# Experts: x gathered in quarter rows and turned by VectorE in blocks of 32x32

## The diff under test

The rows are stored to `normed_rows` in their natural order of columns. Each gather of a set becomes four, one for each block of 32 slots (one expert of the quad): partition 32q + r takes quarter q of the row of slot r, 1 KB. The indices for this (4 times the row, plus q) are made once at the start of the stage: the table of rows is stored to device memory and loaded back with each block of 32 slots spread over all four blocks of partitions, and VectorE multiplies and adds. VectorE then turns each quarter in blocks of 32x32 straight into `XT`. TensorE turns x itself for the first unit only.

```diff
--- before.py
+++ after.py
@@ -3809,6 +3809,7 @@
 
     nc, a = k.nc, k.a
     k.rows_dram = nc.dram_tensor("normed_rows", (S, D), F32).ap()
+    k.slots_dram = nc.dram_tensor("slots_tokens", (P, ROUNDS * QUADS * SETS), U32).ap()
     k.expert_out = nc.dram_tensor("expert_outputs", (2 * S, D), F32).ap()
     k.gates_dram = nc.dram_tensor("chosen_gates", (2 * S, 1), F32).ap()
     with ExitStack() as st:
@@ -4011,8 +4012,7 @@
             for j in range(2 * ST):
                 t, half = divmod(j, 2)
                 act.wait_ge(s_t, j + 1)
-                act.activation(HR[:, t, :].rearrange("p (b k a) -> p b k a", b=KD, k=KD)[:, :, 4 * half:4 * half + 4, :],
-                               TURN(j).rearrange("p (k a b) -> p b k a", k=4, b=KD), ACT.Copy, scale=rstd[:, t:t + 1]).then_inc(s_ca, 1)
+                act.activation(HR[:, t, 512 * half:512 * half + 512], TURN(j), ACT.Copy, scale=rstd[:, t:t + 1]).then_inc(s_ca, 1)
             act.wait_ge(s_gn, 1)
             for t in range(ST):
                 ins = act.activation(eg[:, t, :], GL[:, t, 0:NG], ACT.Exp, bias=neg[:, t:t + 1], accum_out=gs[:, t:t + 1])
@@ -4168,9 +4168,14 @@
     with ExitStack() as st:
         sb = lambda n, shape, dt=F32: st.enter_context(nc.sbuf_tensor(n, shape, dt))
         id_now = [sb(f"ids_now{i}", [P, SETS], U32) for i in range(2)]
-        token_now = [sb(f"tokens_now{i}", [P, SETS], U32) for i in range(2)]
+        quarter_now = [sb(f"quarters_now{i}", [P, QUAD, SETS], U32) for i in range(2)]
+        quarters = to_rows(XR)[:, SETS * KD * P:SETS * KD * P + QUAD * ROUNDS * QUADS * SETS].bitcast(U32).rearrange("p (j c) -> p j c", j=QUAD)
+        quarter_of = sb("quarter_of", [P, 1])
+        quarter_rows = k.rows_dram.rearrange("s (q w) -> (s q) w", q=4)
         id_last, token_last, gate_last = sb("ids_last", [P, SETS], U32), sb("tokens_last", [P, SETS]), sb("gates_last", [P, SETS])
         XG = HR[:, 0:SETS, :]
+        XQ = lambda s, j: XG[:, s, D // 4 * j:D // 4 * j + D // 4]
+        EVERY_EIGHTH = lambda s, kk: XG[:, s, :].rearrange("p (c b) -> p b c", b=KD)[:, kk, :]
         XT = to_rows(XR)[:, 0:SETS * KD * P].rearrange("p (s k c) -> p s k c", s=SETS, k=KD)
         HE = lambda s: k.X[:, 2 * s:2 * s + 2, S:]
         HT = lambda s: HR[:, SETS, DE * s:DE * s + DE].rearrange("p (a c) -> p a c", a=2) if s < 2 else k.X[:, 6:8, S:]
@@ -4183,7 +4188,8 @@
             sem("first_half"), sem("set_done"), sem("x_turned"), sem("x_copied"), sem("silu"), sem("hidden"),
             sem("h_turned"), sem("h_copied"), sem("y_left"), sem("y_right"))
         s_xg, s_ys = k.gathered, [sem(f"scattered{i}") for i in range(SETS)]
-        s_tok, s_id, s_go, s_xr, s_xra = sem("tokens_now"), sem("ids_now"), sem("go"), sem("x_rows"), sem("x_rows_act")
+        s_tok, s_id, s_go, s_xr, s_xra = sem("quarters_now"), sem("ids_now"), sem("go"), sem("x_rows"), sem("x_rows_act")
+        s_put, s_spread, s_lane_of, s_quarters = sem("tokens_put_away"), sem("tokens_spread"), sem("quarter_of"), sem("quarters")
         s_y = [sem(f"chosen{t}") for t in range(ST)]
         s_landed, s_gd, s_gate, s_clear, s_lane, s_token, s_hot = (
             sem("rows_landed"), sem("gates_stored"), sem("gates_last"), sem("last_ids"), sem("lanes"), sem("last_token"), sem("last_hot"))
@@ -4249,15 +4255,16 @@
         @block.gpsimd
         def _(pool):
             def gather(p, u):
-                pool.wait_ge(s_xt, of(p, u, 6, 6))
+                pool.wait_ge(s_xc, of(p, u, 12, 12))
                 b = (u + 1) % 2
-                pool.tensor_copy(token_now[b][:], tokens[:, span(of(p, u, SETS, SETS), SETS)]).then_inc(s_tok, 1)
+                pool.tensor_copy(quarter_now[b][:], quarters[:, :, span(of(p, u, SETS, SETS), SETS)]).then_inc(s_tok, 1)
                 pool.wait_ge(s_tok, of(p, u, 1, 1))
                 for s in range(SETS):
-                    pool.sem_inc(s_go, 1)
-                    pool.indirect_dma_start(out=XG[:, s, :], out_offset=None, in_=k.rows_dram,
-                                            in_offset=bass.IndirectOffsetOnAxis(ap=token_now[b][:, s:s + 1], axis=0),
-                                            bounds_check=S - 1, oob_is_err=False).then_inc(s_xg[s], 16)
+                    for j in range(QUAD):
+                        pool.sem_inc(s_go, 1)
+                        pool.indirect_dma_start(out=XQ(s, j), out_offset=None, in_=quarter_rows,
+                                                in_offset=bass.IndirectOffsetOnAxis(ap=quarter_now[b][:, j, s:s + 1], axis=0),
+                                                bounds_check=4 * S - 1, oob_is_err=False).then_inc(s_xg[s], 16)
 
             def scatter(p, u):
                 for s in range(SETS):
@@ -4272,6 +4279,9 @@
                                             in_=YS[:, s, :], in_offset=None, bounds_check=2 * S - 1, oob_is_err=False).then_inc(s_ys[s], 16)
             first = last_round(pool)
             n = first + LAST
+            for q in range(4):
+                pool.memset(quarter_of[32 * q:32 * q + 32, :], float(q)).then_inc(s_lane_of, 1)
+            pool.wait_ge(s_lane_of, 4)
             pool.tensor_copy(id_last[:], ids[:, span(of(n, 1, SETS, 0), SETS)]).then_inc(s_clear, 1)
             pool.memset(gate_last[:], 0.0).then_inc(s_clear, 1)
             pool.memset(YS[:], 0.0).then_inc(s_clear, 1)
@@ -4287,6 +4297,7 @@
                 pool.indirect_dma_start(out=gate_last[:, s:s + 1], out_offset=None, in_=k.gates_dram,
                                         in_offset=bass.IndirectOffsetOnAxis(ap=id_last[:, s:s + 1], axis=0),
                                         bounds_check=2 * S - 1, oob_is_err=False).then_inc(s_gate, 16)
+            pool.wait_ge(s_quarters, 1)
             with pool.Fori(0, first + 1) as p:
                 for u in range(2):
                     gather(p, u)
@@ -4304,6 +4315,11 @@
         @block.scalar
         def _(act):
             act.sem_inc(s_ya, SETS)
+            act.dma_start(k.slots_dram, tokens[:]).then_inc(s_put, 16)
+            act.wait_ge(s_put, 16)
+            for j in range(QUAD):
+                for q in range(4):
+                    act.dma_start(quarters[32 * q:32 * q + 32, j, :], k.slots_dram[BLOCK * j:BLOCK * (j + 1), :]).then_inc(s_spread, 16)
 
             def silu(s, p, u):
                 act.wait_ge(s_set, of(p, u, 9, s + 1))
@@ -4360,10 +4376,16 @@
         def _(dve):
             dve.sem_inc(s_yb, SETS)
 
-            def x_out(i, p, u):
-                dve.wait_ge(s_xt, of(p, u, 6, i + 1))
+            def x_out(i):
+                dve.wait_ge(s_xt, i + 1)
                 s, half = i % SETS, i // SETS
-                dve.tensor_copy(XT[:, s, 4 * half:4 * half + 4, :].rearrange("p k c -> p (k c)"), C[(i + 1) % 2]).then_inc(s_xc, 1)
+                dve.tensor_copy(XT[:, s, 4 * half:4 * half + 4, :].rearrange("p k c -> p (k c)"), C[(i + 1) % 2]).then_inc(s_xc, 2)
+
+            def turn_quarters(s, p, u):
+                dve.wait_ge(s_set, of(p, u, 9, 3 + s + 1))
+                dve.wait_ge(s_xg[s], of(p, u, 64, 64 + 16))
+                for j in range(QUAD):
+                    dve.transpose(XT[:, s, :, BLOCK * j:BLOCK * (j + 1)], XQ(s, j).rearrange("p (c k) -> p k c", k=KD)).then_inc(s_xc, 1)
 
             def hidden(s, p, u):
                 dve.wait_ge(s_silu, of(p, u, SETS, s + 1))
@@ -4394,12 +4416,15 @@
                 for s in range(SETS):
                     hidden(s, p, u)
                 if not last:
-                    for i in range(6):
-                        x_out(i, p, u + 1)
+                    for s in range(SETS):
+                        turn_quarters(s, p, u)
                     for s in range(SETS):
                         rows_right(s, p, u)
             for i in range(6):
-                x_out(i, 0, 0)
+                x_out(i)
+            dve.wait_ge(s_lane_of, 4)
+            dve.wait_ge(s_spread, 256)
+            dve.tensor_scalar(quarters, quarters, 4.0, quarter_of[:], ALU.mult, ALU.add).then_inc(s_quarters, 1)
             first = last_round(dve)
             n = first + LAST
             with dve.Fori(0, first + 1) as p:
@@ -4431,11 +4456,11 @@
 
         @block.tensor
         def _(pe):
-            def turn_x(i, p, u):
+            def turn_x(i):
                 s, half = i % SETS, i // SETS
-                pe.wait_ge(s_xg[s], of(p, u, 16, 16))
+                pe.wait_ge(s_xg[s], 16)
                 for c in range(4):
-                    ins = pe.transpose(C[(i + 1) % 2][:, c * P:(c + 1) * P], XG[:, s, (4 * half + c) * P:(4 * half + c + 1) * P], k.ident[:])
+                    ins = pe.transpose(C[(i + 1) % 2][:, c * P:(c + 1) * P], EVERY_EIGHTH(s, 4 * half + c), k.ident[:])
                 ins.then_inc(s_xt, 1)
 
             def turn_rows(j):
@@ -4476,7 +4501,7 @@
                     ins.then_inc(s_first, 1)
 
             def unit(p, u, last=False):
-                pe.wait_ge(s_xc, of(p, u, 6, 6))
```

(9 more changed lines are left out.)

## The program it belongs to

```python
def hier_moe(h, w_rg, b_rg, w_re, b_re, w_gate, w_up, w_down):
    ...
    xin = h_pad[row_t].reshape(NB, MOE_BLOCK, D)

    def expert_block(args):
        xb, e = args
        return (jax.nn.silu(xb @ w_gate[e]) * (xb @ w_up[e])) @ w_down[e]

    yb = lax.map(expert_block, (xin, blk_e)).reshape(P, D)
    out = jnp.zeros((T + 1, D), jnp.float32).at[row_t].add(yb.astype(jnp.float32) * row_w[:, None])[:T]
    return out.reshape(B, S, D).astype(h.dtype)
```

## The kernel as it stood

| what | us |
|---|---|
| median of 3 runs | 3552.47 |
| lowest and highest | 3551.42, 3557.42 |
| the profiled execution's own time | 3545.93 |
| span of its trace | 3544.2 |
| TensorE busy in the span | 3410.3 (96%) |
| VectorE busy in the span | 1778.6 (50%) |
| ScalarE busy | 1005.8 (28%) |
| GpSimd busy | 269.3 (8%) |
| first product of the experts, start | 2988.3 |
| matmuls of the experts, weights in `expert_room` and rows in `x_rows`, mean ns of one | 592 |
| copy of turned x, 128x512, mean ns of one | 688 |

### Profiler output for the unedited kernel

How to read it: one execution, slowest core, us unless ns; L and a number is a source line. 1 busy time by engine, 2 the same in 40 slices (tenths; PEclk the granted TensorE clock), 3 DMA queues, 4 the chain that set the end, 5 groups by cost and what they waited for, 6 DMA issues and landing times. The chain is left out here.

```text
span 3544.2 us, 48095 instructions
## 1 busy us (share of the span) xinstructions
PE 3410.3 (96%) x19974; PEld 2558.2 (72%) x19974; DVE 1778.6 (50%) x2913; ACT 1005.8 (28%) x1320; POOL 269.3 (8%) x266
## 2 busy tenths in 40 slices
PE   8999999999999999999999999999998998999999
PEld 6888888756878887887858888877887775333333
DVE  7746547538665368567797433555336333110112
ACT  5211111437422223222326222352334332000001
POOL 2000000200120002000231100100000002001000
PEclk9999999999999999999999999999999999999999
DMA  6423323210244344454342322231321435999996
GB/s 254 136 90 117 110 92 106 68 60 1 72 143 143 107 131 142 141 180 155 120 122 77 103 95 92 89 116 48 95 84 36 139 125 176 422 400 382 394 391 246
DMA packets 320267, 531.73 MB, mean 150 GB/s; under 512 B 19396, under 2 KB 275441, under 8 KB 294192
## 3 DMA queue, kind: packets, MB, share of 16 engines
q1 hardware_dynamic: 308720, 512.19, 40.9%
q0 software_dynamic: 8832, 12.91, 1.1%
q10 hardware_dynamic: 2496, 3.52, 0.4%
HBM read 515.72 MB, written 20.98 MB: 151 GB/s over the span
## 5 line engine op out<-in xcount | busy, mean ns | idle before, releaser
L552 PE MATMUL banks<-operand_hi,trunk_weights_hi 128*128 128x512 f32 (+1 forms) x1568 | 565.8, 361 | 24.6 <-DVE trunk_weights_lo L1347 11.4
L552 PE MATMUL banks<-operand_lo,trunk_weights_hi 128*128 128x512 f32 (+1 forms) x1568 | 557.9, 356 | 0.0
L552 PE MATMUL banks<-operand_hi,trunk_weights_lo 128*128 128x512 f32 (+1 forms) x1568 | 557.8, 356 | 0.0
L552 PEld LDWEIGHTS banks<-operand_hi,trunk_weights_hi 128*128 128x128 f32 x1568 | 297.9, 190 | 74.9 <-DVE trunk_weights_lo L1347 13.1
L4456 PE MATMUL banks<-expert_room,x_rows 128*32 128x512 f32 x1920 | 332.6, 592 | 1.2 <-DVE x_rows L4366 1.2
L552 PEld LDWEIGHTS banks<-operand_lo,trunk_weights_hi 128*128 128x128 f32 x1568 | 298.0, 190 | 41.6
L552 PEld LDWEIGHTS banks<-operand_hi,trunk_weights_lo 128*128 128x128 f32 x1568 | 297.5, 190 | 41.8
L1347 DVE TENSOR_TENSOR trunk_weights_lo<-weight_ring,trunk_weights_hi 128x2048 fp32r<-128x2048 f32 x90 | 206.0, 2289 | 163.0 <-ACT trunk_weights_hi L1302 163.0
L552 PE MATMUL banks<-trunk_hidden_hi,trunk_weights_hi 128*128 128x512 f32 (+1 forms) x672 | 233.2, 347 | 4.1 <-DVE X L1373 1.7
L1302 ACT ACTIVATE trunk_weights_hi<-weight_ring 128x2048 fp32r<-128x2048 f32 x90 | 171.8, 1909 | 215.5 <-PE banks L552 215.5
L552 PE MATMUL banks<-trunk_hidden_hi,trunk_weights_lo 128*128 128x512 f32 (+1 forms) x672 | 230.9, 344 | 0.0
(11 more groups left out here) (621 smaller groups left out, 6298.1 us busy)
## 6 DMA issues: line engine op xcount, KB each, us to landing
weight_ring<-ffn_w SPq DMA_DIRECT2D x120, 1024.0 KB, 5.0
weight_ring<-w_mod SPq DMA_DIRECT2D x72, 1024.0 KB, 4.8
expert_room<-w_gate SPq DMA_DIRECT2D x40, 1024.0 KB, 10.2
expert_room<-w_up SPq DMA_DIRECT2D x40, 1024.0 KB, 9.8
expert_room<-w_down SPq DMA_DIRECT2D x40, 1024.0 KB, 12.3
weight_ring<-w_in SPq DMA_DIRECT2D x26, 1024.0 KB, 5.1
weight_ring<-w_gate SPq DMA_DIRECT2D x16, 1024.0 KB
weight_ring<-w_down SPq DMA_DIRECT2D x16, 1024.0 KB
```

Source lines behind the costliest of these rows:

```text
L552: ins = pe.matmul(bank[:, at:at + width], w, x[:, at:at + width], start=start and n == 0, stop=stop and n == len(passes) - 1)
```

## A guess before measuring

TensorE alone was taken to bound the expert stage: -21.4 us for the transposes of x plus 3 us of allowances gave -18.4 us, from 3552.5 to 3534 us. The range was 3529 to 3550 us.

## On the chip

| | before | after |
|---|---|---|
| median, us | 3554.94 (4 runs, 3551.42 to 3558.60) | 3526.16 (4 runs, 3523.51 to 3528.55) |
| the profiled execution's own time | 3545.93 | 3524.34 |
| span of its trace | 3544.2 | 3522.6 |
| first product of the experts starts | 2988.28 | 2990.99 |
| from there to the end | 555.9 | 531.6 |

The two traces give 24.3 us to the expert stage (555.9 - 531.6).

The account below looks back on a forecast made before the run.

Parts of the forecast that it names:

- The main cause: Expert stage: TensorE alone paces it, so dropping the transposes of x in seven units saves 21.4 us, all on the chain.
- The failed step: Gaps between expert products on TensorE: the transposes of x cost 3.06 us a unit, 21.4 us over seven units.
- A second term that failed: Expert stage: 3 us of loss allowed, 2 us for the first unit's indices and 1 us for the weights.
- The added work on VectorE and GpSimd: Expert units: twelve VectorE turns, about 4 us in some 21 us, and twelve GpSimd gathers, 16 us, all off the chain.
- The rival: Expert gathers: rows crawl between weights' packets, 45 us not 11, x late 5 us in seven units, 3566 us; slower 0.14.

## Looking back

### Why the prediction was right in its direction and wrong in its size

**The main cause, as forecast.** TensorE paced the expert stage without a pause, and the change takes 24 transposes of x out of each of seven units. Per unit 67.45 us became 63.98, and from the first product to the end 555.9 became 531.6 us: 24.3 us. With transposes that nobody reads put back in the old places and all else of the change kept, the kernel took 3555.77 us, 1.0003 (0.9993 to 1.0013) of the kernel before. With only the transposes and copies left out of the kernel before, the stage took the same 531.6 us as with the change. The cause is shown from both sides.

**The failed step: the price of the transposes, 3.06 us a unit forecast, 3.48 measured.** The forecast added up only the time that the chain of waits books to the transposes. It left out that each gap of transposes also makes the block of products behind it 0.137 us longer, which goes with the gap: 3 x 0.137 = 0.41 us a unit, 2.9 us in seven. The trace before held the hint, 3.57 us for a lone block of 32 matmuls against 44.77 / 13 = 3.44 in a row. The runs split the price: 24 transposes in one gap cost 2.62 us (0.109 each), and each gap opened costs 0.29 us more (one transpose in each of three gaps: 1.19 us a unit). The 0.29 us come with the change from 128x32 blocks to transposes of the 128x128 array and back: a filler in the shape of the products in the same three gaps cost its own 0.22 us each and nothing besides. The filler was also an ordinary product with weights of 32 columns; which of these differences counts was not tried one by one.

**A second term that failed: the reserve of 3 us, for which there was no need.** 2 us were for the first unit's indices and 1 us for the weights. In the first unit one set of gathers came 1.65 us after VectorE asked, but its turns were done at 3042 us and TensorE wanted them at 3055: nothing. The weights kept up, at 406 to 426 GB/s. With the failed step this makes the 24.3 us of the stage (18.4 forecast + 2.9 + 3). So the stage alone gave more than the 23.5 us at which the range ended.

**The added work on VectorE and GpSimd: off the chain, as forecast, though longer.** A turn of 128x256 lasts 616 ns in the trace and the next starts some 0.54 us after it did; twelve take 6.5 us in a run and not 4, against 21 us of room. The Trainium skill, "VectorE: DVE Perf Modes", The three transpose paths, has VectorE turn 32x32 blocks only and leave them in SBUF; that agrees with what is done here, where the quarter gathers put each block on the partitions at which its turned form belongs, so that no full 128x128 transpose and no copy out of PSUM is needed.

**The rival, x late by 5 us a unit, did not come.** It supposed that four times the packets crawl between those of the weights. A quarter gather landed in 6.4 us, sooner than a whole-row gather (11.0), and the last one was in place 18 us before VectorE began. The forecast had it there 37 us into a unit, and it was there after 25 us (3080 - 3055): GpSimd began its gathers 4 us into the unit and not 10, and each landed sooner.

**What lies outside the stage.** The medians differ by 28.8 us, the stage by 24.3. The rest fits the scatter ahead of the experts, where the kernels differ in little beside the store of rows: in seven profiled executions of the two kernels and the five variants the first product began between 2987.6 and 3003.3 us, and the kernel before alone ran from 3546.9 to 3560.7 us in 21 runs. The kernel with the transposes put back has the plain store of rows too and took 1.0003 of the time before, so no gain was seen there, and in the two profiled executions the changed kernel reached its first product 2.7 us later than the kernel before. The interval of the first comparison (24 to 32 us) just holds 24.3. The profiled execution of before (3545.93 us) was one of its fastest, and I had measured the stage on it but reckoned from the median of 3552.5 us; with the 24.3 us of the stage that gives 3528.2, and the kernel ran in 3526.2. The range, cut at 23.5 us of gain, had no room on that side, neither for the stage's own gain nor for such scatter. What makes the scatter was not tried.

### What to carry to other kernels

Work of another shape between small-tile products costs more than its own time: price a gap from the neighbours, as the pace of products with and without it (3.43 against 3.57 us here), and not from the transposes' row alone. If it has to stay, put it all in one gap (2.62 us for 24 transposes against 3.48 in several), or give it the tiles of the products. Where one engine paces a stage and the others idle, a longer way round on them is free as long as the last piece is early: here twelve gathers instead of three and 6.5 us of turns had 15 us to spare.

### What the runs showed of the hardware that was not expected

- Going from products in four 128x32 column blocks to transposes of 128x128 and back costs 0.29 us, whether one, four or eight transposes stand in the gap (0.26, 0.59 and 1.02 us in the chain, each with the 0.137 us of the block behind, less 0.109 for each transpose); an insertion in the same blocks costs nothing beside itself.
- Gathers of 128 pieces of 1 KB landed in 6.4 us beside weights at some 420 GB/s, those of 4 KB in 11.0 us; GpSimd's part was 1.0 us for either.
- The median time in which a chunk of weights landed followed the pace of TensorE more than the number of gathers: 12.1 us before, 12.3 with quarter gathers and all transposes back, 13.7 with them in one gap, 16.0 with single ones, 18.6 after. At the pace of the kernel after, but with the whole-row gathers of before, it was 16.9 us, so a part of the last step may be the gathers' (one trace each). The longest was 28.3 us after and 27.5 before, close to the three phases (9 x 3.43 = 31 us) between the freeing of a chunk's room and its use. So probably little more can be taken from TensorE here before the weights are late; that was not tried.
- The granted clock can be below full at the start of the stage. These are the windows of the kernel with the transposes put back (stretch, length, busy time and count of each engine, granted clock, DMA share, GB/s):

```profile
2960.00:2996.37 36.37, 23.85 (x135) 19.34 (x134) 21.96 (x101) 8.04 (x21) 7.86 (x12) 0.81 0.72 193
2996.37:3006.00 9.63, 9.63 (x76) 3.15 (x80) 0.00 (x0) 0.28 (x1) 3.97 (x4) 0.82 0.71 114
3006.00:3016.00 10.00, 10.00 (x96) 3.33 (x92) 0.00 (x0) 2.12 (x3) 1.07 (x2) 1.00 1.02 415
```

In the stretch ahead TensorE was busy 24 of 36 us; the mean of 0.82 in the first 10 us of products lies between the two levels (1.2 and 2.4 GHz), and the first 352 matmuls took 39.66 us where at 1.00 they took 37.97. In the kernel after the clock was 1.00 from the first product on, though TensorE was as busy ahead of it (24 of 36 us, at a mean clock of 0.76), so what decides between the two no run here shows.
